# Expert rows moved by GpSimd's indirect DMAs, row by row, in place of direct DMAs of 16, 32 or 64 rows

**Trace summary.** The page is one execution under the profiler, slowest core; times in us unless marked ns, Lnnn a source line. Parts: engine busy times, 40 slices in busy tenths (PEclk is TensorE's granted clock), DMA queues, the critical chain, the costliest instruction groups (busy, mean ns, idle before and its releaser), DMA issues.

```text
span 1670.3 us, 23081 instructions
## 1 busy us (share of the span) xinstructions
PE 1481.6 (89%) x8909; PEld 956.3 (57%) x8909; DVE 580.0 (35%) x1055; ACT 159.6 (10%) x336; POOL 256.6 (15%) x371
## 2 busy tenths in 40 slices
PE   8899999999999799988798898888987979879896
PEld 6677676767777556545354465454544545546353
DVE  7989999994110541111111111111111111112115
ACT  3122122224000300000000000000000000000001
POOL 4668777720000010000000000000000000000001
PEclk8999999999999799999999999999999999999999
DMA  7546454533586199999999999999999999999995
GB/s 185 148 118 155 117 155 112 156 111 89 163 288 236 39 345 419 410 416 411 408 409 413 414 405 416 409 407 404 416 390 412 374 413 420 405 413 418 406 411 217
DMA packets 175936, 520.06 MB, mean 311 GB/s; under 512 B 23648, under 2 KB 135408, under 8 KB 148336
## 3 DMA queue, kind: packets, MB, share of 16 engines
q1 hardware_dynamic: 163248, 492.42, 77.2%
q0 software_dynamic: 2304, 15.74, 3.0%
q10 hardware_dynamic: 10272, 10.43, 1.9%
HBM read 496.19 MB, written 22.36 MB: 310 GB/s over the span
## 4 chain that ended last, share of the span: by engine, by line
DMA 42%; PE 34%; DVE 15%; issue 6%; SPq 2%; ACT 1%; POOL 0%; DVEq 0%; ACTq 0%; POOLq 0%
DMA e_ring<-in_w_exp_up_dram 41%; PE bank L1540 12%; PE bank L1144 8%; PE bank L1565 4%; PE bank L1469 3%; DVE e_ring L1799 3%; PE bank L1388 2%; DVE e_ring L1792 2%; DVE e_ring L1803 2%; PE bank L1318 2%; DVE e_ring L1795 1%; SPq L624 1%; DVE e_ring L1808 1%; DVE e_ring L1807 1%; DVE e_ring L1791 1%
## 5 line engine op out<-in xcount | busy, mean ns | idle before, releaser
L1540 PE MATMUL bank<-e_ring,xT_exp 128*64 128x256 f32 x4096 | 475.6, 390 | 104.2 <-DMA e_ring<-in_w_exp_up_dram 54.7
L1540 PEld LDWEIGHTS bank<-e_ring,xT_exp 128*64 128x64 f32 x4096 | 295.4, 140 | 292.6 <-DMA e_ring<-in_w_exp_up_dram 72.2
L1565 PE MATMUL bank<-e_ring,hidT 128*64 128x512 f32 x1024 | 241.8, 627 | 35.3 <-DVE hidT L2183 35.3
L1144 PE MATMUL bank<-xT,w_ring 128*128 128x288 f32 x1024 | 268.8, 417 | 0.7 <-issue 0.7
L1144 PEld LDWEIGHTS bank<-xT,w_ring 128*128 128x128 f32 x1024 | 193.8, 194 | 61.4 <-issue 11.0
L2176 DVE TENSOR_TENSOR hid<-bank,sig_exp 128x256 f32<-128x256 f32 x32 | 13.6, 425 | 561.2 <-ACT sig_exp L1083 541.9
L1565 PEld LDWEIGHTS bank<-e_ring,hidT 128*64 128x64 f32 x1024 | 73.8, 144 | 179.7 <-issue 138.0
L835 POOL DMA_INDIRECT e_ring<-expert_rows_out,idx x4 | 3.8, 953 | 1042.3 <-ACT all_stored_mark L850 1041.4
L1469 PE MATMUL bank<-hT,w_ring 128*128 128x288 f32 (+2 forms) x640 | 137.6, 374 | 0.0
L1469 PEld LDWEIGHTS bank<-hT,w_ring 128*128 128x128 f32 x640 | 111.8, 193 | 20.5 <-issue 1.2
L2195 DVE COPY rows<-bank 128x512 f32<-128x512 f32 x30 | 20.8, 692 | 221.2 <-PE bank L1565 221.2
(11 more groups left out here) (384 smaller groups left out, 1212.7 us busy)
## 6 DMA issues: line engine op xcount, KB each, us to landing
e_ring<-in_w_exp_gate_dram SPq DMA_DIRECT2D x64, 2048.0 KB, 27.3
e_ring<-in_w_exp_up_dram SPq DMA_DIRECT2D x63, 2048.0 KB, 28.0
e_ring<-in_w_exp_down_dram SPq DMA_DIRECT2D x63, 2048.0 KB, 23.1
w_ring<-in_w_in_dram SPq DMA_DIRECT2D x32, 1024.0 KB, 6.3
w_ring<-in_w_out_dram SPq DMA_DIRECT2D x16, 1024.0 KB, 5.9
w_ring<-in_w_ple_gate_dram SPq DMA_DIRECT2D x16, 1024.0 KB, 22.6
expert_rows_out<-hT POOLq DMA_DIRECT2D x3, 1536.0 KB, 10.2
w_ring<-in_ssm_w_glu_dram SPq DMA_DIRECT2D x4, 1024.0 KB, 5.3
```

Of the source, the lines that this page charges most:

```text
L1144: last_mm = pe.matmul(out, weights(k), moving[:, k, :], start=(k == 0), stop=(k == n - 1))
L1540: mm = pe.matmul(gu[h * B:(h + 1) * B, s % 2, :], xT_exp[:, c, s // 2, :], w[:, c, h * FH:(h + 1) * FH], start=(s == 0 and c == 0), stop=( ...
L1565: mm = pe.matmul(bank[h * B:(h + 1) * B, y_bank + n, :], hidT[:, c, half, :], e_ring[:, 2 * (NGU + half) + c, h * DH2 + n * 512:h * DH2 + ...
```

**Timings so far.**

| what | value |
|---|---|
| time, median of 3 (lowest to highest) | 1675.85 us (1673.22 to 1676.38) |
| the profiled execution: its time, its span | 1671.98 us, 1670.3 us |
| TensorE busy | 1481.6 us, 89% |
| VectorE, ScalarE, GpSimd busy | 580.0, 159.6, 256.6 us |
| DMA moved | 520.06 MB, mean 311 GB/s |
| chain that ended last, largest shares | DMA 42%, PE 34%, DVE 15% |

**Reference program.**

```python
def expert_block(args):
    xi, e = args
    hid = jax.nn.silu(xi @ w_gate[e]) * (xi @ w_up[e])
    return hid @ w_down[e]
...
g_idx = lax.top_k(pg, 1)          # 4 groups of 8 experts
pe_top, e_idx = lax.top_k(jax.nn.softmax(le_sel, axis=-1), TOP_K)   # TOP_K = 2
experts = g_idx * EXPERTS_PER_GROUP + e_idx
y = expert_dispatch(x, experts.reshape(-1), gates.reshape(-1), w_gate, w_up, w_down)
h = layer_norm(ALPHA * x + merged @ w_out, ...)
x_new = layer_norm(ALPHA * h + y + ple, ...)
```

**Modification.** Loads and stores of a block's rows go from SyncE's and ScalarE's queues to GpSimd's indirect DMAs, one gather and one scatter for a block over all 128 partitions, each partition one half row of 4 KB. Two tables hold a row number for every partition and block; where a partition has no row, 8192 is added, which lies beyond the bound, so that the partition is skipped. The order in which a block's rows lie on the partitions is new: row n of each half goes to partition 4 (n mod 8) + (n div 8), and from the 33rd row on to the second 32 partitions. Blocks beyond 64 rows of an expert, and the store of the last block ahead of the last expert, go by direct DMAs of eight rows each from ScalarE. SyncE waits for the table only behind the last fixed expert. The lists of sizes are left out; the tables are worked out on all partitions.

```diff
+    xs_halves = xs_dram.rearrange("r (h n) -> (r h) n", h=2)
+    ys_halves = ys_dram.rearrange("r (h n) -> (r h) n", h=2)
...
+        TABLES = NTAB + NOV + 1
+        SKIP = 8192.0
+
+
+        tab_f = sb("tab_f", [P, TABLES])
+        tab = sb("tab", [1, TABLES], I32)
+        x_row_tab = sb("x_row_tab", [P, NTAB], I32)
+        y_row_tab = sb("y_row_tab", [P, NTAB], I32)
+        xy_row = sb("xy_row", [P, 2], I32)
+        x_row, y_row = xy_row[:, 0:1], xy_row[:, 1:2]
+        half_row = sb("half_row", [P, 1])
...
+        io_slot = xT[:, 11, 0:B]
...
+        OCTETS = [(h, q) for h in range(2) for q in range(B // 8)]
...
-        def by_size(eng, b, move):
-
-            size = eng.value_load(tab[0:1, ds(b + SIZE, 1)], min_val=0, max_val=2)
-            with eng.If(size > 1):
-                move(B)
-            with eng.Else():
-                with eng.If(size > 0):
-                    move(B // 2)
-                with eng.Else():
-                    move(B // 4)
+        def x_here(eng, b, loads=None):
+
+            if loads is None:
+                eng.wait_ge(xe_landed, b * 16)
+            else:
+                eng.wait_ge(xe_landed, NL * 16)
+                eng.wait_ge(x_landed[0], loads * (16 * len(OCTETS)) + 16)
+
+        def y_free(eng, b, stores=None):
+
+            if stores is None:
+                eng.wait_ge(ye_stored, b * 16)
+            else:
+                eng.wait_ge(ye_stored, NM * 16)
+                eng.wait_ge(x_landed[1], stores * (16 * len(OCTETS)) + 16)
...
-            def x_load(b):
-
-                sp.wait_ge(xeT_ready, b)
-                row = sp.value_load(tab[0:1, ds(b, 1)], min_val=0, max_val=2 * T)
-
-                def move(n):
-                    for h in range(2):
-                        sp.dma_start(x_exp[h * B:h * B + n, :], xs_dram[ds(row, n), h * DH2:(h + 1) * DH2]).then_inc(xe_landed, 16)
-                by_size(sp, b, move)
-
             def expert_load(b, e, between=None):
                 for s in range(NEW):
-                    if s == NGU:
-                        x_load(b + 1)
-                        if between is not None:
-                            between()
+                    if s == NGU and between is not None:
+                        between()
                     expert_piece(b, e, s, False)
...
-            sp.wait_ge(tab_ready, 1)
             expert_load(1, 1, lambda: ple_gate_load(0, 1, 0, gate_done(0, 0)))
...
             expert_load(PLE_END, PLE_END)
+            sp.wait_ge(tab_ready, 1)
...
+            pool.iota(io_slot, [[32, 2], [1, 8], [8, 4]], base=0, channel_multiplier=0,
+                      allow_small_or_imprecise_dtypes=True).then_inc(logitsT_zero, 1)
...
+            def x_gather(b):
+
+                pool.wait_ge(x_rows_ready, b)
+                pool.wait_ge(xeT_ready, b)
+                pool.indirect_dma_start(x_exp, None, xs_halves[:, :], bass.IndirectOffsetOnAxis(ap=x_row, axis=0),
+                                        bounds_check=2 * XROWS - 1, oob_is_err=False).then_inc(xe_landed, 16)
+
+            def y_scatter(b):
+
+                pool.wait_ge(y_rows_ready, b + 1)
+                pool.wait_ge(ye_act, b + 1)
+                pool.wait_ge(ye_dve, b + 1)
+                pool.indirect_dma_start(ys_halves[:, :], bass.IndirectOffsetOnAxis(ap=y_row, axis=0), y_exp, None,
+                                        bounds_check=2 * YROWS - 1, oob_is_err=False).then_inc(ye_stored, 16)
+
+            pool.wait_ge(rows_sorted, 16 * 2 * NT)
+            x_gather(1)
+            for b in range(PLE_END + 1):
+                x_gather(b + 2)
+                y_scatter(b)
...
-            def x_load_first():
-
-                row = act.value_load(tab[0:1, 1:2], min_val=0, max_val=2 * T)
-
-                def move(n):
-                    for h in range(2):
-                        act.dma_start(x_exp[h * B:h * B + n, :], xs_dram[ds(row, n), h * DH2:(h + 1) * DH2]).then_inc(xe_landed, 16)
-                by_size(act, 1, move)
-
-            def y_store(b, further):
-                row = b * B + (XROWS - NM * B) if further else act.value_load(tab[0:1, ds(b, 1)], min_val=0, max_val=2 * T)
-
-                def move(n):
-                    act.wait_ge(ye_act, b + 1)
-                    act.wait_ge(ye_dve, b + 1)
-                    for h in range(2):
-                        act.dma_start(ys_dram[ds(row, n), h * DH2:(h + 1) * DH2], y_exp[h * B:h * B + n, :]).then_inc(ye_stored, 16)
-                if further:
-                    move(B)
-                else:
-                    by_size(act, b, move)
-
-            def expert(b, first, middle=None, further=False):
+            def slots(v, h, q):
+                n0 = h * B + q // 4 * 32
+                return v[n0 + q % 4:n0 + 32:4, :]
+
+            def x_load(i):
+
+                b = i + NM + 2
+                row = act.value_load(tab[0:1, ds(b, 1)], min_val=0, max_val=2 * T)
+                act.wait_ge(xeT_ready, b)
+                for h, q in OCTETS:
+                    act.dma_start(slots(x_exp, h, q), xs_dram[ds(row + 8 * q, 8), h * DH2:(h + 1) * DH2]).then_inc(x_landed[0], 16)
+
+            def y_store(i, row):
+
+                b = i + NM
+                act.wait_ge(ye_act, b + 1)
+                act.wait_ge(ye_dve, b + 1)
+                for h, q in OCTETS:
+                    act.dma_start(ys_dram[ds(row + 8 * q, 8), h * DH2:(h + 1) * DH2], slots(y_exp, h, q)).then_inc(x_landed[1], 16)
+
+            def expert(b, first=False, middle=None, stores=None):
                 act.wait_ge(ew_used, b * NEW + NGU)
                 act.activation(sig_exp[:], bank[:, 0, 0:FH], ACT.Sigmoid).then_inc(gsig_ready, 1)
                 if middle is not None:
                     middle()
                 act.wait_ge(ew_used, b * NEW + NEW)
                 if not first:
-                    act.wait_ge(ye_stored, b * 32)
+                    y_free(act, b, stores)
                 copy(y_exp[:, 0:512], bank[:, 3, :]).then_inc(ye_act, 1)
...
+            def further(i):
+                x_load(i)
+                expert(i + NM, stores=i)
+                y_store(i, i * B + XROWS)
+
+            count = further_blocks(act, further)
+            expert(count + NM, stores=count)
+            y_store(count, act.value_load(tab[0:1, ds(count + NM, 1)], min_val=0, max_val=2 * T))
 
             act.wait_ge(ew_used, count * NEW + (NL * NEW + NGU))
             act.activation(sig_exp[:], bank[:, 0, 0:FH], ACT.Sigmoid).then_inc(gsig_ready, 1)
-            act.wait_ge(ye_stored, count * 32 + NL * 32)
-            act.wait_ge(xe_landed, count * 32 + NL * 32)
+            y_free(act, None, count + 1)
+            x_here(act, None, count)
...
-                pe.wait_ge(xe_landed, b * 32)
+            def x_turn(b, loads=None):
+                x_here(pe, b, loads)
...
+            def x_rows(b):
+
+                dve.tensor_copy(x_row, x_row_tab[:, ds(b, 1)]).then_inc(x_rows_ready, 1)
+
+            def y_rows_of(b):
+
+                dve.tensor_copy(y_row, y_row_tab[:, ds(b, 1)]).then_inc(y_rows_ready, 1)
...
+            n_rows, y_rows, skip = (o[0][:, 2 * k:2 * k + 2, :].rearrange("p a e -> p (a e)")[:, 0:NTAB] for k in range(3))
...
+            own(dve.tensor_scalar(skip, n_rows, 2.0, half_row[:], ALU.mult, ALU.is_le))
+            own(dve.tensor_scalar(y_rows, y_rows, 2.0, half_row[:], ALU.mult, ALU.add))
+            own.wait()
+            own(dve.tensor_scalar(n_rows, tab_f[:, 0:NTAB], 2.0, half_row[:], ALU.mult, ALU.add))
+            own(dve.scalar_tensor_tensor(out=y_row_tab[:], in0=skip, scalar=SKIP, in1=y_rows, op0=ALU.mult, op1=ALU.add))
+            own.wait()
+            own(dve.scalar_tensor_tensor(out=x_row_tab[:], in0=skip, scalar=SKIP, in1=n_rows, op0=ALU.mult, op1=ALU.add))
+            own.wait()
+            x_rows(1)
...
+            def expert(b, first, middle=None, stores=None):
 
                 hidden(b)
                 x_copy(b + 1)
+                x_rows(b + 2)
                 hidden_copy(b)
                 if middle is not None:
                     middle()
                 dve.wait_ge(ew_used, b * NEW + NEW)
                 if not first:
-                    dve.wait_ge(ye_stored, b * 32)
+                    y_free(dve, b, stores)
+                y_rows_of(b)
```

More of the change, by code:

```diff
@@ L185, in build @@
         SHARE = 3 * D // 8
-        SIZE = NTAB + NOV + 1
-        tab_f = sb("tab_f", [1, SIZE + NL + NOV + 2])
-        tab = sb("tab", [1, SIZE + NL + NOV + 2], I32)
+        TABLES = NTAB + NOV + 1
[7 more added lines that the diff above has]
+        half_row = sb("half_row", [P, 1])
         all_stored_mark = sb("all_stored_mark", [1, 1])
@@ L272, in build @@
         fold_sel = sb("fold_sel", [P, RW])
-        ov_sum = sb("ov_sum", [1, NOV * NE])
+        ov_sum = sb("ov_sum", [P, NOV * NE])
         x_first = xT[:, 0:4, :].rearrange("p k t -> p (k t)")[:, 0:DH2]
         logitsT = xT[:, 8, :]
+        io_slot = xT[:, 11, 0:B]
```

(129 more changed lines are left out.)

**Forecast.** From 640 us on the DMA engines bound the kernel; about 10 us and a little more gained, less about 1 us, 3 to 4 us and 0 to 3 us, leaves about 6 us: 1669 us, range 1659 to 1680.

**After the run.** The kernel now needs 2.6% less time.

The changed kernel takes 1628.66 us, median of 4 (1628.13 to 1636.14); the kernel before, run beside it on the same chip, took 1674.53 us. The ratio is 0.9737 with a 95% interval of 0.9706 to 0.9769, so 44 us less (45.9 us between the two medians), where 1669 us were forecast with a range of 1659 to 1680.

The account below looks back on a forecast made before the run.

Parts of the forecast that it names:

- the rows' price: Experts' stage: stores' queue 16.8 us, loads another 17 us; cutting 31% of 34 us gives about 10 us.
- The padding: Blocks move 16, 32 or 64 rows, 784 stored where exact blocks hold about 540; removing this gives about 10 us.
- The uneven shares: Rows dealt over groups: a block of 18 gives first groups three turns, last two; 3 to 4 us come back.
- The costs feared: Software-dynamic packets cost about 1 us; sixteen direct stores at the end hold up the gathers 0 to 3 us.
- the other side of the forecast: Skipped rows still cost descriptors on every engine, or short direct stores use few engines: about 1682 us; chance 0.17 slower.

**Why the prediction was wrong.**

**The direction was right, the size was not: 44 us instead of 6.** The forecast said that only DMA engine time taken out of the experts' stage can shorten the kernel. That held: the engines are full before and after, and the stage got shorter by 44.5 us, which is the engine time that went out of it, 44.2 us by the packet records (1039.7 to 995.5 us per engine).

**The step that failed: the rows' price was read from the rows' own packets.** The forecast took the time of the stores' packets, doubled it for the loads and called the sum, 34 us, the whole cost of moving rows, of which 31% go with the padding. Nothing in it let the weights get cheaper. But the weights gave most: 23552 packets of 16 KB took 638.2 ns each before and 616.7 ns after, 31.6 us of engine time. **The main cause of the 44 us is that the rows' loads, as direct DMAs of each half of the partitions, slowed the weight packets that moved beside them; as indirect DMAs over all 128 partitions they don't.** Before, the weight packets in flight while rows were loaded took 667, 721 and 800 ns beside loads of 16, 32 and 64 rows, and all others 618.5 ns, which adds up to 28.9 us of engine time. With the loads put back as direct DMAs, padded as they were, in a kernel that has rows on neighbouring partitions and is otherwise the changed one, the time went from 1643.4 to 1678.4 us, and a weight packet from 617.8 to 638.7 ns.

**It is the split, not the bytes, the queue or the padding.** An additional load of 128 rows in each of 30 blocks, from a queue without weights, cost 40 us as one direct DMA of 128 partitions and 113 us as two of 64, with the same rows, partitions and bytes. What differed was the cut (and sixteen more short completion packets for each load, of 9 to 12 ns each). With the split loads the weights' queue needed 40.3 instead of 37.9 us of engine time per MB, and a weight packet in flight beside them took 828 ns, beside the whole ones 618 ns. With padding alone put back, and the DMAs indirect, a weight packet took 616.2 ns. The split itself was tested with halves of 64 partitions alone; for the halves of 16 and 32 that moved before, the slow weight packets beside them (667 and 721 ns) are the evidence.

The trace names no engine and no partition for a packet, so how the two halves get in the way is argued. The Trainium skill bears on it: its page "SBUF — State Buffer", section "Door 1: The DMA port swizzle", says that the lower 64 partitions reach only eight of the sixteen ports, and the upper 64 the other eight. The Trainium skill's page "DMA: Bandwidth & Descriptors", section "The descriptor swizzle", says that in a transfer to 128 partitions each engine writes one port. By these, a half, if it is spread over sixteen engines, puts them on eight ports, and a whole puts each engine on its own; the two loads above agree (+113 and +40 us). The Trainium skill's page "DMA: Bandwidth & Descriptors", section "Back-pressure in remote DMA", says for transfers between cores that a stalled write also stalls the engine's other queues; no run here shows that step by itself. That it is writes into SBUF that collide fits the stores, which read it: with the stores indirect and the loads direct, weight packets were as slow (638.7 ns) as with both direct (638.2 ns), and before, those in flight beside a direct store and no load took 621 ns, those beside neither 618 ns.

**The padding was sized well.** About 10 us were forecast for exact numbers of rows; with padding put back alone, indirect and dealt, the kernel took 1642.4 us, 13.7 us more, of which 9.9 us lie in the stage. The rows' own packets gave 13.1 us of engine time, 36.7 before and 23.6 after; a direct load's were dearer than the stores' that the forecast had doubled (199 against 166 ns for 4 KB).

**The uneven shares were a real term.** The forecast gave 3 to 4 us back for blocks whose rows don't fill all groups of partitions. With rows on neighbouring partitions instead of dealt over the groups, the kernel took 1643.4 us, 14.7 us more; the stage was 11.3 us longer, though its packets added up to nearly the same engine time (998.0 against 995.5 us). That fits a stage that goes at the pace of its fullest engine, though the trace doesn't tell engines apart. How much unevenness is left in the dealt kernel was not measured.

**The costs feared were small.** An indirect row packet is not dearer, though about 1 us was allowed for it: 161 ns for 4 KB after, against 166 ns for a direct store before. Skipped partitions do leave packets, as the other side of the forecast feared of their descriptors, but short ones: GpSimd's queue shows 8352 packets from 640 to 1590 us whether blocks are exact or padded, and the 4-byte packets rose from 3.2 to 5.7 us of engine time in all. The sixteen direct stores at the end delayed the gathers by 1.2 us, of the 0 to 3 allowed; from the end of the last weight packet to the end of the kernel it is 40.5 us, where it was 37.8.

So the three parts of the change, undone: rows on neighbouring partitions add 15 us to the changed kernel, padding adds 14 us to it, and direct loads, with their padding, add 35 us to the kernel with rows on neighbouring partitions. They overlap and don't add up.

**What to carry to other kernels.**

In a stage in which the DMA engines are full, a small direct load can cost more than its own packets when each of its DMAs covers half of the partitions or fewer: compare the time per MB of the big stream with and without it, not the small queue's share. Lay a side stream out over all 128 partitions in one transfer, and deal few rows evenly over the groups; an indirect DMA over 128 partitions that skips most of them did no harm here. An uneven throughput line in a full stage (366 to 429 GB/s here before the change, 417 to 428 after it but for the last slice) is the sign to look for. It doesn't say why: with rows on neighbouring partitions the line was uneven too (388 to 427 GB/s), but the weight packets were not slow (617.8 ns, where 638.2 ns were measured before). Look at the duration of the big stream's packets, and at those beside the small transfers above all.

**What the runs showed of the hardware.**

- Two direct loads of 64 partitions each, 256 KB apiece, in each of 30 blocks took a stream of 16 KB weight packets to a mean of 651.5 ns, and to 828 ns in the time beside them; one load of the same 128 partitions left it at 616.6 ns (616.7 ns without any). The row packets of the split loads took 219 ns, of the whole ones 162 ns.
- An indirect DMA over 128 partitions leaves the same number of packets however many rows are out of bounds (8352 from 640 to 1590 us with 8.56 MB and with 12.21 MB). Over the stage there are 922 more 4 KB packets with padding and 922 fewer of 4 bytes in its queue, so a skipped partition leaves a packet of 4 bytes, whose mean is 9 ns.
- Stores of rows that read SBUF in halves did not slow the weight writes beside them in a way that the packets show (638.2 against 638.7 ns with indirect stores; before, 621 ns for the weight packets beside a store and no load, 618 ns for those beside neither).
